# Input panels ahead of the first sample tile, inner tokens in one row, and meta parts first in their step

## The chip, the cores and the metric

The kernel runs on the eight cores of one Trainium2 chip. Each core has five engines that run their own instruction streams: TensorE (PE; its weight loads, PEld, lie beside the matmuls), VectorE (DVE), ScalarE (ACT), GpSimd (POOL) and SyncE (SP), which here issues most of the DMA transfers. The metric is device time in microseconds (us) of the slowest core; the time given for the kernel is the median of its runs.

## What is computed

One encoder layer runs on two batches with shared weights: a prompt of 2048 tokens and a sample of 512, each with the same 16 meta tokens put in front and dropped at the end. The width D is 1024. `_rms(x)` divides by the root of the mean square.

```
u = _rmsnorm(h, norm1_g);  z = u @ w_in                      # 1024 -> 1792
xa, gb, gc, xp, xf = z split as 384, 384, 384, 384, 256
a = gb * _short_conv(gc * xa, conv_w)                        # 3 taps along the tokens
p = _multiscale_pool(xp, pool_w, pool_scale)                 # mean of 2, 4, 8, 16 tokens minus self, @ pool_w
f = real part of fft2 over (tokens, 64 channels), 4 heads of xf
h = h + (concat(_rms(a), _rms(p), _rms(f)) * mix_g) @ w_out
gate, up = _rmsnorm(h, norm2_g) @ w_gate_up
h = h + (silu(gate) * up) @ w_down
y = _rmsnorm(h, final_g)[:, 16:]
```

## The kernel before

**Tiling.** Every core computes 322 output tokens in five arcs: four of the prompt (two run forward, two backward, as mirror images for the Fourier heads) and one of the sample, 64 tokens each and one more in two of them. Around each arc it takes neighbours for the convolution and the pool, 80 tokens an arc (`WIDE`), 400 columns in all (`COLS`). The own tokens lie transposed, 128 channels on the partitions and 400 columns, in eight blocks (`KD`) that come in four transfers (`load_own`, L398). The pool needs all 80 columns of an arc, XA and GATE_C the inner 68 (`CONV_W`, from column 6), GATE_B the inner 66; so those panels read five short runs out of each row.

**Precision.** Every matrix is split into a high and a low part (fp32r) and a product is three matmuls: high by high, low by high, high by low (`split_product`, L136 to L138). ScalarE makes the high part of a weight unit (128x1024, 0.52 MB; L543, `split_units`), VectorE the low part (L736). ScalarE also makes the high parts of the own tokens (L597), VectorE their low parts (L742).

**The input product.** w_in for the convolution and the pool is twelve panels of 128 outputs, each one weight unit and 24 matmuls, in the order `PANEL`: POOL 0, POOL 1, XA 0, GATE_C 0, GATE_B 0, POOL 2, XA 1, GATE_C 1, GATE_B 1, XA 2, GATE_C 2, GATE_B 2. They are called panels 0 to 11 below. Panel 1's matmuls stand in another order (L1008, L1011). A step of the loop over panels holds, on every engine, the panel and the side work that tables give to it. After panel 2 TensorE sums the squares of the own tokens over channels (L1059), from which ScalarE and VectorE take the root `rstd_in`; all scaling of the panels' results waits for it.

**The Fourier heads** need all tokens, not only the core's own. The tokens come as 21 tiles of 128x1024 (`load_tile`, L391): tiles 0 to 3 are the sample, tile 4 (`META_TILE`) the meta tokens, 5 to 20 the prompt. ScalarE squares a tile into a mean square (L551), GpSimd makes its root (`rms`, an add L455 and a power L457), ScalarE scales the tile's piece of the DFT table by it (L563), and TensorE multiplies (`tile`, L1051). The meta tile instead is split: ScalarE makes two high parts (L616), VectorE two low ones (`meta_low`, L831 and L834), and TensorE multiplies these parts (L1021) twice: once for the sample, after panel 6, and once for the prompt, after panel 7. `TILES` says which tiles are multiplied in which step, and `META_SPLIT` = 5 in which step the meta parts are made. Tile 0 alone stands ahead of panel 0.

**The pool.** VectorE writes `zp`, a pool panel times `rstd_in` (L784), into one of two buffers. GpSimd makes the windows in eight operations: a sum step (L473, L476, L479, L482) and a mean (L464) for each of four window sizes; roots of tiles stand between them where `TILES` puts them. VectorE subtracts self (L778), ScalarE and VectorE split the result (L620, L796).

**Banks.** The panels' results go to two PSUM banks in turn (panels 2 and 3 to two others), and a panel waits until VectorE has used what stood in its bank. So panel 7 waits until `zp` of pool panel 2, which is panel 5, is made.

**Queues and the start.** SP issues, in this order: tile 0, the first table piece, unit 0, the four pieces of `own`, unit 1, constants, units 2 and 3, then tiles and units in turn. ScalarE issues a small transfer of constants. Ahead of everything TensorE runs `WARM` = 13 matmuls of 512 columns on zeros (L990). After the twelve panels come the pool and Fourier products, `w_out`, the gate and up products, `w_down` and the final norm, all unchanged here.

## Time and profile before

| what | value |
|---|---|
| median of 3 runs | 421.44 us (421.21 to 445.12) |
| the profiled execution | 410.1 us |
| its span on the slowest core, core 2 | 408.1 us |
| spans of the eight cores | 403.4 to 408.1 us |
| PE, PEld busy on core 2 | 383.0 us (94%), 375.0 us (92%) |
| DVE, ACT, POOL busy | 230.3 us (56%), 183.1 us (45%), 88.3 us (22%) |
| DMA | 64.60 MB, mean 158 GB/s |
| the chain that ended last, by engine | PE 84%, DVE 6%, POOL 3%, DMA 2% |

The span runs from the first to the last instruction of a core; the profiled execution's own time is a little longer. The busy share is an average over the whole span. The page also cuts the span into 40 slices of 10.2 us; three of its rows are

```profile
PE   6999979999999999999999999999999999999920
PEclk9699989999999999999999999999999999999975
DMA  6998864885546323765454454545554466350006
```

where a digit is the busy share in tenths, for PEclk the granted clock of TensorE in tenths of full speed. TensorE is full from slice 2 to the last two, but for slice 6, and the clock is low in slice 2 and a little low in slice 6. In the rows further down a timeline gives start, duration, engine, line, operation, result and operand, the number of instructions put together, and in brackets how long the engine was idle before and what ended that.

### The profile page before, as it was taken

What the parts mean: (1) busy time and instruction counts of PE and PEld (TensorE: products, weight loads), DVE (VectorE), ACT (ScalarE), POOL (GpSimd) and SP (SyncE); (2) the same over time, 40 slices, a digit from 0 to 9 for tenths busy, and PEclk for the clock granted to TensorE, in tenths of its full rate; (3) what the DMA queues carried; (4) which work ended last, traced back from release to release, by engine and by line L of the source; (5) the groups of instructions that cost most, each with busy time, mean ns of one, the idle gap of its engine ahead of it and who ended that gap; (6) DMA issues with size and microseconds to landing.
All of it is one profiled execution on the core that took longest, in us unless ns stands there. A gap on an engine that the chain in (4) does not pass through costs nothing.

```text
span 408.1 us, 6323 instructions; the slowest of 8 cores (403.4 to 408.1 us)
## 1 busy us (share of the span) xinstructions
PE 383.0 (94%) x2538; PEld 375.0 (92%) x2538; DVE 230.3 (56%) x325; ACT 183.1 (45%) x296; POOL 88.3 (22%) x112
## 2 busy tenths in 40 slices
PE   6999979999999999999999999999999999999920
PEld 2899979999999999999999999999999999999910
DVE  0659864365976479876665656656564542332060
ACT  2786653566873367553425244252435332332110
POOL 0056984632100014211010101101010000000030
PEclk9699989999999999999999999999999999999975
DMA  6998864885546323765454454545554466350006
GB/s 179 318 327 284 296 227 144 211 266 142 164 136 190 108 65 107 196 200 166 145 155 155 141 152 131 150 152 153 157 131 128 111 162 165 121 162 3 2 32 97
DMA packets 20237, 64.60 MB, mean 158 GB/s; under 512 B 2160, under 2 KB 5488, under 8 KB 20208
## 3 DMA queue, kind: packets, MB, share of 16 engines
q1 hardware_dynamic: 19920, 63.78, 53.7%
q0 software_dynamic: 144, 0.39, 0.5%
q8 instruction: 20, 0.33, 0.3%
q10 hardware_dynamic: 144, 0.02, 0.1%
q14 instruction: 9, 0.07, 0.0%
HBM read 62.87 MB, written 1.32 MB: 157 GB/s over the span
## 4 chain that ended last, share of the span: by engine, by line
PE 84%; DVE 6%; POOL 3%; DMA 2%; issue 1%; ACT 1%; DVEq 0%; SPq 0%; POOLq 0%; ACTq 0%
PE bank L136 25%; PE bank L138 25%; PE bank L137 25%; PE bank L1051 7%; DMA w_raw_sb<-w_in_panels 2%; PE bank L1059 1%; POOL window_means_sb L464 1%; DVE w_lo_sb L736 1%; PE bank L1008 1%; PE bank L1021 1%; DVE sums_T_lo_sb L742 1%; DVE residual_sb L982 1%; ACT w_hi_sb L543 1%; POOL window_sums_sb L476 0%; POOL window_sums_sb L473 0%
## 5 line engine op out<-in xcount | busy, mean ns | idle before, releaser
L736 DVE TENSOR_TENSOR w_lo_sb<-w_raw_sb,w_hi_sb 128x1024 fp32r<-128x1024 f32 (+2 forms) x91 | 124.0, 1376 | 82.8 <-ACT w_hi_sb L543 82.7
L136 PE MATMUL bank<-v_hi_sb,w_hi_sb 128*128 128x322 f32 x352 | 109.7, 312 | 0.0
L138 PE MATMUL bank<-v_hi_sb,w_lo_sb 128*128 128x322 f32 x352 | 109.6, 311 | 0.0
L137 PE MATMUL bank<-v_lo_sb,w_hi_sb 128*128 128x322 f32 x352 | 109.5, 311 | 0.0
L543 ACT ACTIVATE w_hi_sb<-w_raw_sb 128x1024 fp32r<-128x1024 f32 (+2 forms) x91 | 91.9, 1028 | 3.1 <-DMA w_raw_sb<-w_in_panels 3.1
L137 PEld LDWEIGHTS bank<-v_lo_sb,w_hi_sb 128*128 128x128 f32 x352 | 66.5, 189 | 0.1
L138 PEld LDWEIGHTS bank<-v_hi_sb,w_lo_sb 128*128 128x128 f32 x352 | 66.5, 189 | 0.0
L136 PEld LDWEIGHTS bank<-v_hi_sb,w_hi_sb 128*128 128x128 f32 x352 | 66.3, 188 | 0.1
L136 PE MATMUL bank<-act_hi_sb,w_hi_sb 128*128 128x322 f32 x176 | 54.8, 311 | 0.0
L137 PE MATMUL bank<-act_lo_sb,w_hi_sb 128*128 128x322 f32 x176 | 54.7, 311 | 0.0
L138 PE MATMUL bank<-act_hi_sb,w_lo_sb 128*128 128x322 f32 x176 | 54.6, 310 | 0.0
L522 POOL TENSOR_TENSOR gate_up_product_sb<-silu_sb,up_sb 128x322 f32<-128x322 f32 x22 | 23.0, 1044 | 131.9 <-DVE up_sb L968 131.9
L701 ACT ACTIVATE silu_sb<-gate_sb 128x322 f32<-128x322 f32 x22 | 10.4, 474 | 86.9 <-DVE gate_sb L964 86.9
L1051 PEld LDWEIGHTS bank<-dft_table_scaled_sb,x_raw_sb 128*128 128x128 f32 x320 | 37.9, 194 | 3.8 <-ACT dft_table_scaled_sb L563 3.4
L1051 PE MATMUL bank<-dft_table_scaled_sb,x_raw_sb 128*128 128x130 f32 (+1 forms) x320 | 38.5, 279 | 2.5 <-ACT dft_table_scaled_sb L563 2.5
L137 PEld LDWEIGHTS bank<-act_lo_sb,w_hi_sb 128*128 128x128 f32 x176 | 33.3, 189 | 0.0
L136 PEld LDWEIGHTS bank<-act_hi_sb,w_hi_sb 128*128 128x128 f32 x176 | 33.2, 189 | 0.0
L138 PEld LDWEIGHTS bank<-act_hi_sb,w_lo_sb 128*128 128x128 f32 x176 | 33.2, 188 | 0.0
L136 PE MATMUL bank<-own_tokens_hi_sb,w_hi_sb 128*128 128x340 f32 (+2 forms) x88 | 31.3, 356 | 0.8 <-DVE own_tokens_lo_sb L742 0.8
L577 ACT ACTIVATE squares_sb<-residual_sb 128x322 f32<-128x322 f32 x16 | 7.5, 467 | 50.8 <-DVE residual_sb L976 50.8
L137 PE MATMUL bank<-own_tokens_lo_sb,w_hi_sb 128*128 128x340 f32 (+2 forms) x88 | 30.3, 344 | 0.0
L138 PE MATMUL bank<-own_tokens_hi_sb,w_lo_sb 128*128 128x340 f32 (+2 forms) x88 | 30.2, 343 | 0.0
(135 smaller groups left out, 505.8 us busy)
## 6 DMA issues: line engine op xcount, KB each, us to landing
w_raw_sb<-w_gu_panels SPq DMA_DIRECT2D x44, 512.0 KB, 4.3
w_raw_sb<-w_down_blocks SPq DMA_DIRECT2D x22, 512.0 KB, 4.5
x_raw_sb<-x_tiles SPq DMA_DIRECT2D x20, 512.0 KB, 6.5
w_raw_sb<-w_in_panels SPq DMA_DIRECT2D x12, 512.0 KB, 9.0
w_raw_sb<-w_out_panels SPq DMA_DIRECT2D x5, 512.0 KB, 4.2
own_tokens_sb<-own SPq DMA_DIRECT2D x4, 400.0 KB, 11.2
residual_sb<-residual SPq DMA_DIRECT2D x1, 1288.0 KB, 10.5
out<-residual_sb SPq DMA_DIRECT2D x4, 322.0 KB, 6.5
```

The lines of the kernel that those rows point to most:

```text
L136: pe.matmul(out, w[0], x[0], start=first, stop=False, skip_group_check=True)
L137: pe.matmul(out, w[0], x[1], start=False, stop=False, skip_group_check=True)
L138: return pe.matmul(out, w[1], x[0], start=False, stop=last, skip_group_check=True)
L464: return pool.tensor_tensor(win[rows, :, :], d[rows, :, at:at + ARC + 1], icnt[rows, :, :], ALU.mult)
L522: pool.tensor_tensor(prod[:, j % 2, :], silu[:, j % 2, :], up[:, j % 2, :], ALU.mult).then_inc(prod_made, 1)
L543: act.activation(w_hi[:, slot(u), 0:n], w_raw[:, u % RAW, 0:n], ACT.Copy).then_inc(w_hi_made, 1)
L577: act.activation(sq_slot(e, n), src, ACT.Square).then_inc(sq_made, 1)
L701: act.activation(silu[:, j % 2, :], gate[:, j % 2, :], ACT.Silu).then_inc(silu_made, 1)
L736: dve.tensor_tensor(w_lo[:, slot(u), 0:n], w_raw[:, u % RAW, 0:n], w_hi[:, slot(u), 0:n].bitcast(F32), ALU.subtract).then_inc(w_lo_made, 1)
L742: return dve.scalar_tensor_tensor(out=out, in0=src, scalar=gain, in1=hi.bitcast(F32), op0=ALU.mult, op1=ALU.subtract)
L982: dve.tensor_tensor(h1[:, m, :], h1[:, m, :], r_mix[:, 0, :], ALU.mult).then_inc(scaled_made, 1)
L1051: ins = pe.matmul(out, token_tile(t)[:, P * f:P * f + P], x_table[:, x_slot(t) % XTAB, 0:table_width(t)], start=t == 0 and f % 4 == 0, sto ...
```

## The change

**The start.** The four `own` pieces are first on SP's queue. Unit 0 is loaded in two halves by ScalarE's queue, and its high and low parts are made by halves; panel 0 begins with the first half. Units 1 to 3 follow `own`; tile 0 and the first table piece come behind unit 3. `WARM` is 34. Tile 0's products stand with tile 1's, after panel 3.

**The columns.** The host puts the inner 68 tokens of each arc first (340 columns, `NEAR`), and then the 6 before and the 6 behind of each arc. XA and GATE_C read one run of 340; GATE_B reads five runs of 66 with a stride of 68. `zp` and other scaled results are gathered back into arcs: `zp` in three writes, of 68, 6 and 6 columns an arc.

**GpSimd.** The roots of tiles 0 to 2 stand behind the sums of the own squares. Every later root stands one step earlier.

**The meta parts** are made first in step 5 on ScalarE and VectorE, ahead of the pooled parts, of the weight units and of `zp`; they stood last. ScalarE squares tiles 0 and 1 before the root of the own tokens, and tile 2 after table piece 0.

```diff
-WARM = 13
+WARM = 34
...
-                load_tile(0)
-                load_table(0)
-                load_unit(0)
-                load_own(0)
-                for i in range(1, 4):
-                    load_own(i)
-                load_unit(1)
-                sp.dma_start(cols[:, COL_ONES:COL_N], ...)
-                load_unit(2)
-                load_unit(3)
+                for i in range(4):
+                    load_own(i)
+                load_unit(1)
+                load_unit(2)
+                sp.dma_start(cols[:, COL_ONES:COL_N], ...)
+                load_unit(3)
+                load_tile(0)
+                load_table(0)
...
@@ GpSimd: roots of tiles
-                rms(0)
-
...
-                rms(1)
-                rms(2)
+                for t in range(3):
+                    rms(t)
...
-                        for t in TILES[s][i:i + 1]:
+                        for t in (TILES + [LAST_TILES[0:1]])[s + 1][i:i + 1]:
                             if 0 < t < XT - 2:
                                 rms(t + 2)
                         for q, first in windows:
                             window_step(q, first + i)
...
@@ ScalarE
+                act.dma_start(w_raw[:, 0, 0:D // 2], c["w_in_panels"][0, :, 0:D // 2]).then_inc(w_first_landed, 16)
+                act.dma_start(w_raw[:, 0, D // 2:D], c["w_in_panels"][0, :, D // 2:D]).then_inc(w_landed[0], 16)
...
-                square_tile(0)
-                scale_table(0)
-                split_units(0)
+                act.wait_ge(w_first_landed, 16)
+                act.activation(w_hi[:, 0, 0:D // 2], w_raw[:, 0, 0:D // 2], ACT.Copy).then_inc(w_first_hi_made, 1)
...
                     tiles(TILES[s])
+                    if s == META_SPLIT:
+                        meta_high()
                     if s - 1 in MINUS_AT[:-1]:
                         pool_high(MINUS_AT.index(s - 1))
                     split_units(SPLIT_TO[s])
                     if s == 0:
+                        square_tile(0)
+                        square_tile(1)
+                        take_root(N_IN, bank[:, IN_MS_BANK, 0:COLS], COLS, D)
+                        scale_table(0)
+                        square_tile(2)
                         scale_table(1)
-                        square_tile(2)
-                        take_root(N_IN, bank[:, IN_MS_BANK, 0:COLS], COLS, D)
                         scale_table(2)
-                    if s == META_SPLIT:
-                        meta_high()
...
@@ VectorE
-                    dve.tensor_tensor(zp[:, q % 2, :, :], arcs(work_bank(s)[:, 0:COLS], WIDE), r_arcs, ALU.mult)\
+                    out, z = zp[:, q % 2, :, :], work_bank(s)
+                    dve.tensor_tensor(out[:, :, CONV_LO:CONV_LO + CONV_W], near(z), near(r_in), ALU.mult).then_inc(zp_made, 1)
+                    dve.tensor_tensor(out[:, :, 0:CONV_LO], far(z)[:, :, 0:CONV_LO], far(r_in)[:, :, 0:CONV_LO], ALU.mult)\
                         .then_inc(zp_made, 1)
+                    dve.tensor_tensor(out[:, :, CONV_LO + CONV_W:WIDE], far(z)[:, :, CONV_LO:FAR_W],
+                                      far(r_in)[:, :, CONV_LO:FAR_W], ALU.mult).then_inc(zp_made, 1)
...
+                    if s == META_SPLIT:
+                        meta_low()
                     split_units(SPLIT_TO[s])
                     if s - 1 in MINUS_AT[:-1]:
                         pool_low(MINUS_AT.index(s - 1))
...
-                    if s == META_SPLIT:
-                        meta_low()
...
@@ TensorE
+                    kind, n = PANEL[s][0], (COLS, NEAR, NEAR, ARCS * GATE_W)[PANEL[s][0]]
+                    out = work(work_of(s), n)
+                    if kind == GATE_B:
+                        out = arcs(out, GATE_W)
+                        own = lambda k: [near(x[:, k, :])[:, :, OWN - CONV_LO:OWN - CONV_LO + GATE_W] for x in (xT_hi, xT_lo)]
+                    else:
+                        own = lambda k: [x[:, k, 0:n] for x in (xT_hi, xT_lo)]
...
-                tile(0)
                 for s in range(PANELS):
                     panel(s)
...
+def near_first():
+
+    at = np.arange(COLS).reshape(ARCS, WIDE)
+    inner = (np.arange(WIDE) >= CONV_LO) & (np.arange(WIDE) < CONV_LO + CONV_W)
+    return np.concatenate([at[:, inner].reshape(-1), at[:, ~inner].reshape(-1)])
```

**The order on SP's queue at the start.** `x_raw_sb` is a token tile, `w_raw_sb` a weight unit, `dft_table_sb` a piece of the DFT table, and `xN` counts equal transfers in a row. Before:

```order
L391 DMA x_raw_sb<-x_tiles 128x1024
L395 DMA dft_table_sb<-table 128x512
L384 DMA w_raw_sb<-w_in_panels 128x1024
L398 DMA own_tokens_sb<-own 128x2x400 x4
L384 DMA w_raw_sb<-w_in_panels 128x1024
L408 DMA constant_columns_sb<-columns 128x453
L384 DMA w_raw_sb<-w_in_panels 128x1024 x2
L391 DMA x_raw_sb<-x_tiles 128x1024
```

And in the changed kernel:

```order
L400 DMA own_tokens_sb<-own 128x2x400 x4
L386 DMA w_raw_sb<-w_in_panels 128x1024 x2
L407 DMA constant_columns_sb<-columns 128x453
L386 DMA w_raw_sb<-w_in_panels 128x1024
L393 DMA x_raw_sb<-x_tiles 128x1024
L397 DMA dft_table_sb<-table 128x512
L393 DMA x_raw_sb<-x_tiles 128x1024
```

Tile 0 and the table piece went from the head to behind unit 3, and unit 0 is no longer on this queue.

**The order on GpSimd in the windows of pool panel 0.** Sum steps and means alternate; L455 and L457 are a tile's root (add, then power). Before:

```order
L473 TENSOR_TENSOR window_sums_sb<-z_pool_sb 128x5x79 [waits zp_made,ones_landed,x_rstd_made]
L464 TENSOR_TENSOR window_means_sb<-window_sums_sb,constant_columns_sb 32x325 [waits pool_step]
L476 TENSOR_TENSOR window_sums_sb<-window_sums_sb 128x5x77 [waits pool_step]
L464 TENSOR_TENSOR window_means_sb<-window_sums_sb,constant_columns_sb 32x325 [waits pool_step]
L479 TENSOR_TENSOR window_sums_sb<-window_sums_sb 128x5x73 [waits pool_step]
L464 TENSOR_TENSOR window_means_sb<-window_sums_sb,constant_columns_sb 32x325 [waits pool_step]
L455 TENSOR_TENSOR tile_mean_sq_eps_sb<-tile_mean_sq_sb,constant_columns_sb 128x1 [waits x_squared,pool_step]
L457 TENSOR_TENSOR tile_rstd_sb<-tile_mean_sq_eps_sb,constant_columns_sb 128x1 [waits x_eps_added]
L482 TENSOR_TENSOR window_sums_sb<-window_sums_sb 32x5x65 [waits x_rstd_made]
L464 TENSOR_TENSOR window_means_sb<-window_sums_sb,constant_columns_sb 32x325 [waits pool_step]
```

In the changed kernel:

```order
L473 TENSOR_TENSOR window_sums_sb<-z_pool_sb 128x5x79 [waits zp_made,ones_landed,x_rstd_made]
L464 TENSOR_TENSOR window_means_sb<-window_sums_sb,constant_columns_sb 32x325 [waits pool_step]
L455 TENSOR_TENSOR tile_mean_sq_eps_sb<-tile_mean_sq_sb,constant_columns_sb 128x1 [waits x_squared,pool_step]
L457 TENSOR_TENSOR tile_rstd_sb<-tile_mean_sq_eps_sb,constant_columns_sb 128x1 [waits x_eps_added]
L476 TENSOR_TENSOR window_sums_sb<-window_sums_sb 128x5x77 [waits pool_step]
L464 TENSOR_TENSOR window_means_sb<-window_sums_sb,constant_columns_sb 32x325 [waits pool_step]
L455 TENSOR_TENSOR tile_mean_sq_eps_sb<-tile_mean_sq_sb,constant_columns_sb 128x1 [waits x_squared,pool_step]
L457 TENSOR_TENSOR tile_rstd_sb<-tile_mean_sq_eps_sb,constant_columns_sb 128x1 [waits x_eps_added]
L479 TENSOR_TENSOR window_sums_sb<-window_sums_sb 128x5x73 [waits pool_step]
L464 TENSOR_TENSOR window_means_sb<-window_sums_sb,constant_columns_sb 32x325 [waits pool_step]
```

Two roots (of tile 3 and of the meta tile) now stand among the first six operations, where one (of tile 3) stood behind them; the meta tile's root stood behind the last mean.

**The order on VectorE in step 5**, from the pooled result of pool panel 0 on (`bank` is a PSUM bank with a panel's result, `meta_parts_sb` and `meta_table_scaled_sb` the meta tile's parts). Before:

```order
L778 TENSOR_TENSOR pooled_sb<-window_means_sb,z_pool_sb 128x130 [waits windowed]
L778 TENSOR_TENSOR pooled_sb<-window_means_sb,z_pool_sb 128x64
L778 TENSOR_TENSOR pooled_sb<-window_means_sb,z_pool_sb 128x128
L736 TENSOR_TENSOR w_lo_sb<-w_raw_sb,w_hi_sb 128x1024 [waits w_hi_made]
L796 TENSOR_TENSOR pooled_lo_sb<-pooled_sb,pooled_hi_sb 128x322 [waits p_hi_made]
L784 TENSOR_TENSOR z_pool_sb<-bank,rstd_in_sb 128x400 [waits pooled_made,work_done]
L831 TENSOR_TENSOR meta_parts_sb<-x_meta_sb,meta_parts_sb 32x1024 [waits meta_hi_made]
L834 SCALAR_TENSOR_TENSOR meta_table_scaled_sb<-dft_table_sb,tile_rstd_sb,meta_table_scaled_sb 32x388 [waits table_scaled]
```

In the changed kernel:

```order
L782 TENSOR_TENSOR pooled_sb<-window_means_sb,z_pool_sb 128x128
L840 TENSOR_TENSOR meta_parts_sb<-x_meta_sb,meta_parts_sb 32x1024 [waits meta_hi_made]
L843 SCALAR_TENSOR_TENSOR meta_table_scaled_sb<-dft_table_sb,tile_rstd_sb,meta_table_scaled_sb 32x388 [waits table_scaled]
L740 TENSOR_TENSOR w_lo_sb<-w_raw_sb,w_hi_sb 128x1024 [waits w_hi_made]
L804 TENSOR_TENSOR pooled_lo_sb<-pooled_sb,pooled_hi_sb 128x322 [waits p_hi_made]
L789 TENSOR_TENSOR z_pool_sb<-bank,rstd_in_sb 128x5x68 [waits pooled_made,work_done]
L790 TENSOR_TENSOR z_pool_sb<-bank,rstd_in_sb 128x5x6
L792 TENSOR_TENSOR z_pool_sb<-bank,rstd_in_sb 128x5x6
```

The two low parts of the meta tile moved ahead of a weight unit, the pooled low part and `zp` of pool panel 2.

## Rows read from the trace of the kernel before

**Rows 1.** Cores: us from first to last instruction, mean granted TensorE clock.
```profile
core 0: 403.4 us, clock 0.983
...
core 2: 408.1 us, clock 0.969
```

**Rows 2.** TensorE's timeline, core 2, 0 to 66 us: start, us, what, [idle before].
```profile
1.20 5.73 PE L990 MATMUL bank<-window_means_sb 128*128 128x512 bf16 x13 [1.20 <-DVE window_means_sb L727]
9.46 2.92 PE L1051 MATMUL bank<-dft_table_scaled_sb,x_raw_sb 128*128 128x128 f32 x16 [2.53 <-ACT dft_table_scaled_sb L563]
13.17 0.67 PE L136 MATMUL bank<-own_tokens_hi_sb,w_hi_sb 128*128 128x400 f32 x1 [0.80 <-DVE own_tokens_lo_sb L742]
...
19.48 0.39 PE L1008 MATMUL bank<-own_tokens_hi_sb,w_hi_sb 128*128 128x400 f32 x1
...
27.88 0.83 PE L1059 MATMUL bank<-square_sums_sb,constant_columns_sb 128*128 128x400 f32 x2
...
33.19 1.95 PE L1051 MATMUL bank<-dft_table_scaled_sb,x_raw_sb 128*128 128x128 f32 x16
34.90 0.42 PE L136 MATMUL bank<-own_tokens_hi_sb,w_hi_sb 128*128 128x330 f32 x1
...
53.45 1.11 PE L1021 MATMUL bank<-meta_table_scaled_sb,meta_parts_sb 96*128 96x128 f32 x8 [2.66 <-DVE meta_table_scaled_sb L834]
54.39 0.38 PE L136 MATMUL bank<-own_tokens_hi_sb,w_hi_sb 128*128 128x340 f32 x1
...
59.84 1.90 PE L1021 MATMUL bank<-meta_table_scaled_sb,meta_parts_sb 96*128 96x130 f32 x16
...
65.11 0.40 PE L136 MATMUL bank<-own_tokens_hi_sb,w_hi_sb 128*128 128x330 f32 x1
```

**Rows 3.** Windows: busy PE, PEld, DVE, ACT, POOL; clock; DMA share; GB/s.
```profile
16.00:18.00 2.00, 2.00 (x9) 1.99 (x8) 1.14 (x3) 1.12 (x2) 0.00 (x0) 0.68 1.02 356
56.00:58.00 2.00, 2.00 (x9) 2.00 (x8) 0.49 (x1) 2.00 (x5) 1.82 (x3) 0.50 0.61 147
```

**Rows 4.** ScalarE's timeline, core 2: the landings of `own` and of unit 1.
```profile
11.73 1.15 ACT L597 ACTIVATE own_tokens_hi_sb<-own_tokens_sb,constant_columns_sb 128x400 fp32r<-128x400 f32 x2 [0.59 <-DMA own_tokens_sb<-own]
...
18.31 1.06 ACT L543 ACTIVATE w_hi_sb<-w_raw_sb 128x1024 fp32r<-128x1024 f32 x1 [0.28 <-DMA w_raw_sb<-w_in_panels]
```

**Rows 5.** TensorE's timeline, core 3: the warm-up.
```profile
1.20 4.38 PE L990 MATMUL bank<-window_means_sb 128*128 128x512 bf16 x13 [1.20 <-DVE window_means_sb L727]
```

**Rows 6.** TensorE's timeline, core 2: panels 5 and 6, columns 400 and 340.
```profile
41.05 0.34 PE L136 MATMUL bank<-own_tokens_hi_sb,w_hi_sb 128*128 128x400 f32 x1
...
44.32 0.35 PE L136 MATMUL bank<-own_tokens_hi_sb,w_hi_sb 128*128 128x400 f32 x1
...
47.16 0.33 PE L136 MATMUL bank<-own_tokens_hi_sb,w_hi_sb 128*128 128x340 f32 x1
...
49.64 0.33 PE L136 MATMUL bank<-own_tokens_hi_sb,w_hi_sb 128*128 128x340 f32 x1
```

**Rows 7.** GpSimd's timeline, core 2: the windows of pool panel 0.
```profile
33.88 1.67 POOL L473 TENSOR_TENSOR window_sums_sb<-z_pool_sb 128x395 f32<-128x395 f32 x1 [4.32 <-DVE z_pool_sb L784]
...
40.97 0.81 POOL L464 TENSOR_TENSOR window_means_sb<-window_sums_sb,constant_columns_sb 32x325 f32<-32x325 f32 x1
...
42.12 0.67 POOL L457 TENSOR_TENSOR tile_rstd_sb<-tile_mean_sq_eps_sb,constant_columns_sb 128x1 f32<-128x1 f32 x1
...
43.84 1.67 POOL L464 TENSOR_TENSOR window_means_sb<-window_sums_sb,constant_columns_sb 32x325 f32<-32x325 f32 x1
```

**Rows 8.** VectorE's timeline, core 2, behind those windows.
```profile
45.54 0.63 DVE L778 TENSOR_TENSOR pooled_sb<-window_means_sb,z_pool_sb 128x130 f32<-128x130 f32 x3 [0.17 <-POOL window_means_sb L464]
47.66 1.82 DVE L736 TENSOR_TENSOR w_lo_sb<-w_raw_sb,w_hi_sb 128x1024 fp32r<-128x1024 f32 x1 [1.49 <-ACT w_hi_sb L543]
...
50.45 0.56 DVE L784 TENSOR_TENSOR z_pool_sb<-bank,rstd_in_sb 128x400 f32<-128x400 f32 x1
...
52.32 1.07 DVE L834 SCALAR_TENSOR_TENSOR meta_table_scaled_sb<-dft_table_sb,tile_rstd_sb,meta_table_scaled_sb 32x388 fp32r<-32x388 f32 x1
```

More of the change, by code:

```diff
@@ L49 @@
 CONV_LO, CONV_W = 6, 68
+NEAR = ARCS * CONV_W
+FAR_W = WIDE - CONV_W
 GATE_W = 66
@@ L238, in build @@
         arcs = lambda a, n: a.rearrange("p (a n) -> p a n", n=n)
-        r_arcs = arcs(r_in[:, :], WIDE)
-        r2_arcs = arcs(r_in2[:, :], WIDE)
+        near, far = lambda a: arcs(a[:, 0:NEAR], CONV_W), lambda a: arcs(a[:, NEAR:COLS], FAR_W)
         slot = lambda u: u % SPLIT
@@ L399, in load_own @@
                         .then_inc(own_landed[i], 16)
+                for i in range(4):
+                    load_own(i)
+                load_unit(1)
+                load_unit(2)
+                sp.dma_start(cols[:, COL_ONES:COL_N], c["columns"][:, COL_ONES:COL_N]).then_inc(ones_landed, 16)
+                load_unit(3)
                 load_tile(0)
                 load_table(0)
[L403 to L410 removed]
                 for t in range(1, META_TILE):
@@ L469, in window_step @@
                     if i == 0:
-                        pool.wait_ge(zp_made, q + 1)
+                        pool.wait_ge(zp_made, 3 * q + 3)
                         if q:
@@ L507, in _ @@
                             window_step(q, first + i)
-                for t in LAST_TILES[:-2]:
+                for t in LAST_TILES[1:-2]:
                     rms(t + 2)
@@ L804, in read_conv @@
                         dve.tensor_tensor(xa2[:, :, :], arcs(src[:, 0:ARCS * CONV_W], CONV_W),
-                                          r2_arcs[:, :, CONV_LO:CONV_LO + CONV_W], ALU.mult).then_inc(xa_made, 1)
+                                          near(r_in2), ALU.mult).then_inc(xa_made, 1)
                         return
@@ L822, in read_conv @@
                                                                     in1=taps[:, a0:a1, :], op0=ALU.mult, op1=ALU.add))
-                        chain.step(dve.tensor_tensor(taps[:, :, :], taps[:, :, :], r_arcs[:, :, OWN:OWN + ARC + 1], ALU.mult))
+                        chain.step(dve.tensor_tensor(taps[:, :, :], taps[:, :, :], near(r_in)[:, :, OWN - CONV_LO:OWN - CONV_LO + ARC + 1],
+                                                     ALU.mult))
                         return
@@ L837, in meta_low, with first_low @@
                         .then_inc(meta_lo_made, 1)
-                split_units(0)
+                def first_low(half, hi_made, made):
+                    part = slice(half * D // 2, (half + 1) * D // 2)
+                    dve.wait_ge(hi_made, 1)
+                    dve.tensor_tensor(w_lo[:, 0, part], w_raw[:, 0, part], w_hi[:, 0, part].bitcast(F32), ALU.subtract)\
+                        .then_inc(made, 1)
+                first_low(0, w_first_hi_made, w_first_lo_made)
                 for k in range(KD):
+                    if k == 2:
+                        first_low(1, w_hi_made, w_lo_made)
                     dve.wait_ge(own_hi_made, k + 1)
@@ L999, in panel @@
                     u = unit_of_panel(s)
-                    pe.wait_ge(*((w_hi_made, u + 1) if s == 1 else (w_lo_made, u + 1)))
-                    lo, n = ((0, WIDE), (CONV_LO, CONV_W), (CONV_LO, CONV_W), (OWN, GATE_W))[PANEL[s][0]]
-                    out = arcs(work(work_of(s), ARCS * n), n)
-                    own = lambda k: [arcs(x[:, k, :], WIDE)[:, :, lo:lo + n] for x in (xT_hi, xT_lo)]
+                    pe.wait_ge(*((w_first_lo_made, 1) if s == 0 else (w_hi_made, u + 1) if s == 1 else (w_lo_made, u + 1)))
+                    kind, n = PANEL[s][0], (COLS, NEAR, NEAR, ARCS * GATE_W)[PANEL[s][0]]
[5 more added lines that the diff above has]
+                        own = lambda k: [x[:, k, 0:n] for x in (xT_hi, xT_lo)]
                     if s == 1:
@@ L1015, in panel @@
                                 pe.wait_ge(own_lo_made, k + 1)
+                            if s == 0 and k == KD // 2:
+                                pe.wait_ge(w_lo_made, 1)
                             ins = split_product(pe, out, unit(u, k), own(k), k == 0, k == KD - 1)
@@ L1069, in _ @@
                         for t in TILES[s]:
-                            if t > 0:
-                                tile(t)
+                            tile(t)
                             if t == TILES[LAST][0]:
@@ L1319 @@
         residual = np.concatenate([sequences[which][at % len(sequences[which])] for which, at in own])
-        inputs.append(dict(shared, own=asc(tokens.T).reshape(KD, P, COLS), residual=asc(residual.T).reshape(KD, P, TOK),
+        inputs.append(dict(shared, own=asc(tokens[near_first()].T).reshape(KD, P, COLS), residual=asc(residual.T).reshape(KD, P, TOK),
                            table=table, split_constants=rc, columns=cc))
```

12 lines of the change are left out of this document (7 added, 5 removed).

## The prediction

> **What bounds the kernel now.** I read the cores first, then TensorE's timeline on the slowest core, then its clock by stage, and last the engines that TensorE waits for. The cores end between 403.4 and 408.1 us and core 2 is the slowest [rows 1]; all that follows is core 2 unless it says otherwise. Its profiled execution took 410.1 us, 2.0 more than the span.
>
> TensorE is the bound nearly everywhere. From panel 8 (65.11 us) on it runs almost without a gap, and the change touches little there. The losses lie before that, and the reader should see three in the timeline [rows 2]. First, the start: 13 warm-up matmuls end at 6.93 us, then 2.53 us of waiting, the products of tile 0, 0.80 us of waiting, and panel 0 only at 13.17 us; panel 1 starts at 19.48 us. Second, 2.66 us of waiting for the meta tile's low parts, ahead of the row at 53.45 us. Third, what follows that wait: panel 7 runs from 54.39 to 59.84 us, 5.45 us, because the clock row of 56 to 58 us reads 0.50, which is the 1.2 GHz level [rows 3]; it fell behind those 2.66 us of idle.
>
> **What the start becomes.** The change puts the four pieces of `own` first on SP's queue, moves unit 0 in two halves to ScalarE's queue, and puts tile 0 and the first table piece behind unit 3. Transfers land in the order of their bytes. Before, 0.52 MB (tile 0), 0.26 (table), 0.52 (unit 0) and 0.41 (first `own` piece) make 1.72 MB at the landing that ScalarE takes up at 11.73 us; three more pieces and unit 1 make 3.47 MB at 18.31 us [rows 4]. That is 3.76 us per MB. Now the last `own` piece is at 0.52 + 4 x 0.41 = 2.16 MB, so it lands at 11.73 + 0.44 x 3.76 = 13.4 us, and unit 1 is at 2.69 MB, so 15.4 us. From unit 1's landing to panel 1 it took 19.48 - 18.31 = 1.17 us, so panel 1 can start at 16.55 us, 2.9 earlier.
>
> Two other things could hold panel 1. The warm-up: 512 columns at 1.2 GHz are 0.427 us, so 13 take 5.55 at that level; core 2's took 5.73, but core 3's took 4.38 [rows 2, 5], so there the clock rose within them. If it rises on core 2 with the 13th, the other 21 take 0.213 each (512 columns at 2.4 GHz) and the warm-up ends at 6.93 + 4.5 = 11.4 us. Panel 0's 24 matmuls at 0.182 (18 of 400 columns took 44.32 - 41.05 = 3.27 us [rows 6]) are 4.4 us, so it ends at 15.8 us. The last `own` piece: 13.4 us, two high copies of 1.15 us in all [rows 4], about as much for the low parts behind them: also about 15.8 us. Both are 0.7 us ahead of 16.55. If the clock never rose in the warm-up, it would end at 1.2 + 34 x 0.44 = 16.2 us and panel 1 would start at 20.6, 4.1 later than I take; core 3 speaks against it.
>
> No row shows two large transfers on two queues at once. If ScalarE's queue cost SP's nothing, unit 1 would be at 2.16 MB, 13.4 us, and panel 0's end at 15.8 would bind: 0.8 us better. I take the shared pace, since SP's queue alone already filled the 16 engines (share 1.02, 356 GB/s, at 16 to 18 us [rows 3]). The Trainium skill says on its page "DMA: Bandwidth & Descriptors", section "Issuing engines are not separate DMA queues", that transfers started by different engines run on the same 16 DMA engines and interleave. By that rule the sum below stands at 415.3; without it, it would be 414.5. The share of 1.02 agrees with it.
>
> **Tile 0, and the rows of inner tokens.** Tile 0's products now stand behind panel 3: a tile there takes 34.90 - 33.19 = 1.71 us [rows 2], added. A panel of 340 columns in five runs took 49.64 - 47.16 = 2.48 us for 15 matmuls, 0.1653 each, while 400 columns in one run took 0.1817, which is 15 ns over 400 columns at 2.4 GHz [rows 6]. In one run 340 should take 0.1417 + 0.015 = 0.1567, so 8.6 ns less, times 24 is 0.21 us for a panel, times six panels (XA and GATE_C) 1.2 us. The bounds are 0 (no gain from one run) and 1.2. GATE_B's three panels stay in five runs, with a stride of 68 in place of 80; between 0 and 0.6 (three times 0.21) worse, I take 0.1, since the runs keep their length.
>
> **The meta wait.** VectorE makes the meta tile's low parts behind the pool's windows. GpSimd's window work for panel 0 begins at 33.88 and ends at 43.84 + 1.67 = 45.51 us; VectorE subtracts at 45.54 [rows 7, 8]. The sum of squares that starts this chain moves from 27.88 by 2.9 (start) and 0.2 (panel 2); `zp` in three writes in place of one costs about 0.2. So the windows begin at 31.0. They take 11.63 us as before, plus the meta tile's root, now between two of them: an add and a power, from 40.97 + 0.81 = 41.78 to 42.12 + 0.67 = 42.79, 1.0 us [rows 7]. End 43.6 us. The subtraction takes 0.63, then the low parts come at once: from 50.45 + 0.56 = 51.01 to 52.32 + 1.07 = 53.39, 2.4 us [rows 8]. They are made at 46.6 us. TensorE arrives without the wait at 53.45 - 2.66 = 50.79, less 2.9, plus 1.7 (tile 0), less 0.6 (panels 2, 3 and 6), at 49.0 us. The wait of 2.66 us goes, with 2.4 us to spare. With it the half clock of panel 7: 24 x 0.1653 = 4.0 us in place of 5.45, so 1.4 less. ScalarE's two meta copies, ahead of the pooled high part now, need the meta root only, which is made before the third window step; they lie under the windows.
>
> What is late next is `zp` of pool panel 2 (panel 5): panel 7 writes to panel 5's bank and waits until `zp` is made from it. It stood ahead of the meta parts and now stands behind them, a `w_lo` and a `pooled_lo`. Before, 45.54 + 0.63 = 46.17 to 50.45 were 4.3 us, 1.49 of them a wait for ScalarE's high part [rows 8]. So `zp` is finished between 46.6 + 2.8 + 0.8 = 50.2 us and, if that wait stays, 51.7 us. Panel 7 is due at 49.0 + 0.94 (53.45 to 54.39, [rows 2]) = 49.9. A new wait of 0 to 1.8 us; I take 0.3, since ScalarE's part is no longer behind the meta root.
>
> **The sum.** -2.9 (start) + 1.7 (tile 0) - 1.2 (one run) + 0.1 (GATE_B) - 2.7 (meta wait) - 1.4 (half clock) + 0.3 (new wait) = -6.1 us. Core 2's span goes from 408.1 to 402.0 and its execution from 410.1 to 404.0. The median of the runs shown is 421.44, 11.3 above the profiled one; I carry the same 6.1 over: 415.3 us, 1.5% less. A difference of 2%, 8.4 us here, is about what a measurement of this kernel can tell from no change.
>
> **Rivals.** (a) The chain through GpSimd becomes the bound. The same window product took 0.81 us in one place and 1.67 in another [rows 7]. Four of the eight operations run at the short price; at the long one the windows end 4 x 0.86 = 3.4 us later, `zp` with them, and panel 7 waits up to 3.7 us, perhaps with the clock down again (1.4): a gain of 1.0 to 4.5, 417 to 420.5 us. For it: the new margin at panel 7 is near nothing. Against it: VectorE's work beside the windows stays the same. The Trainium skill's "GPSIMD Engine Reference", section "1. Specifications", says that GpSimd shares its SBUF interfaces with VectorE and contends with instructions of two SBUF inputs. By that rule every window step beside a VectorE weight split runs at the long price and the time is the 420 end of this case; the two prices agree with it.
>
> (b) The slowest core gains more than core 2 does. Core 0 ended at 403.4 us with a mean clock of 0.983 against 0.969 [rows 1], so half clock and arrivals explain part of the spread. If the change makes all cores alike, the slowest is a core like 0, which has no half clock to win back: 403.4 - (6.1 - 1.4) = 398.7, 9.4 below 408.1: 412 us. For it: the change removes what differs between cores. Against it: the ends also spread in the output's last transfers, which it leaves alone.
>
> (c) Slower than before, by the clock alone. Panel 0 may run in bits, as each `own` piece lands, with a gap ahead of panel 1; if TensorE falls to 1.2 GHz there and stays there up to panel 4, every us of work done takes two. 6.1 us are used up once 12.2 us of the stretch run at that level, and it decides from there; all of 16.6 to 33.3 us at half clock would give 415.3 + 16.7 = 432 us. For it: 2.5 us of idle dropped the clock twice. Against it: the gaps that I work out are below 1 us each.
>
> **How the numbers follow.** The forecast, a gain of 4.6 to 7.9 us (413.5 to 416.8), has 0.60; (a) 0.20; (b) 0.16; (c) 0.04. The range takes in the upper half of (b) and most of (a): 411.8 to 419.0. Faster by over 2% is (b) for the most part, 0.17; slower by over 2% is part of (c), 0.03; within 2% the rest, 0.80.
>
> **What would show it.** Panel 1 at 16 to 17 us with the clock at 2.4 GHz from panel 0 on; tile 0 and tile 1 together behind panel 3; XA and GATE_C matmuls 0.157 us apart; windows ending near 43.6 us; no wait ahead of the sample's meta products near 49 us, and full clock in panel 7; at most half a us of waiting ahead of panel 7; panel 8 at about 59.2 us in place of 65.11, and from there the same distance to the end but for 0.3. The prediction is wrong if `own` or unit 1 lands as late as before, if the clock is low in panels 0 to 3, or if `zp` of panel 2 or the sample's copies come over 1 us late.

## The result: 421.13 us beside 421.39, and a clock that fell

| | before | changed |
|---|---|---|
| median | 421.39 us (4 runs, 421.21 to 445.12) | 421.13 us (4 runs, 420.93 to 423.0) |
| profiled execution | 410.1 us | 421.3 us |
| span, slowest core | 408.1 us | 419.3 us |
| PE busy | 383.0 us (94%) | 400.9 us (96%) |

The two medians are alike, and the comparison gives 1.0284, 95% interval [1.0254, 1.0314]. Of the kernel before, the comparison takes undisturbed executions, near 409.5 us by that ratio (421.1 / 1.0284), some 12 us below that median, while the changed kernel had none in which all cores kept their clock. The forecast was 415.3, with 411.8 to 419.0 as its range, so it missed.

The cores of the changed kernel, which answer to [rows 1] (span, mean granted TensorE clock):

```profile
core 0: 399.5 us, clock 0.983
core 1: 399.5 us, clock 0.985
core 2: 418.0 us, clock 0.914
core 3: 419.3 us, clock 0.912
core 4: 398.4 us, clock 0.985
core 5: 399.1 us, clock 0.986
core 6: 418.1 us, clock 0.912
core 7: 418.3 us, clock 0.914
```

Four cores end at 398 to 400 us, 4 to 9 us ahead of before; the other four, in the pairs 2, 3 and 6, 7, end at 418 to 419 with a mean clock of 0.91. So the kernel did become faster, and lost it again on some cores. Where it lost it is read from the windows of a fallen core, core 3 (busy PE, PEld, DVE, ACT, POOL, granted clock, DMA share, GB/s), the answer to [rows 3]:

```profile
18.00:20.00 2.00, 2.00 (x12) 2.00 (x12) 0.83 (x1) 2.00 (x5) 1.79 (x3) 0.95 1.07 272
20.00:22.00 2.00, 2.00 (x12) 2.00 (x11) 2.00 (x2) 2.00 (x4) 1.76 (x1) 0.81 0.90 300
178.00:180.00 2.00, 2.00 (x14) 2.00 (x14) 2.00 (x4) 0.00 (x0) 1.25 (x1) 0.81 0.74 227
180.00:182.00 2.00, 2.00 (x15) 2.00 (x13) 0.51 (x2) 1.83 (x4) 0.47 (x1) 0.88 0.96 236
```

The granted clock falls to 0.81 between 18 and 20 us and comes back between 180 and 182. 0.81 of 2.4 GHz is 1.95 GHz, between the two levels that [rows 3] and the page showed. TensorE was busy without a gap when it fell and when it rose. Core 0 in the same execution keeps 1.00:

```profile
20.00:22.00 2.00, 2.00 (x14) 2.00 (x13) 1.88 (x3) 1.70 (x3) 0.86 (x2) 1.00 0.97 339
160.00:162.00 2.00, 2.00 (x15) 2.00 (x14) 1.10 (x2) 0.87 (x2) 1.45 (x1) 1.00 0.79 172
```

On core 0, TensorE's timeline answers to [rows 2] (start, duration, what, idle before):

```profile
1.20 10.22 PE L1009 MATMUL bank<-window_means_sb 128*128 128x512 bf16 x34 [1.20 <-DVE window_means_sb L731]
...
16.11 0.34 PE L1031 MATMUL bank<-own_tokens_hi_sb,w_hi_sb 128*128 128x400 f32 x1
...
48.28 1.00 PE L1046 MATMUL bank<-meta_table_scaled_sb,meta_parts_sb 96*128 96x128 f32 x8
49.12 0.37 PE L138 MATMUL bank<-own_tokens_hi_sb,w_hi_sb 128*128 128x340 f32 x1
...
52.44 0.32 PE L138 MATMUL bank<-own_tokens_hi_sb,w_hi_sb 128*128 128x340 f32 x1
...
52.90 1.90 PE L1046 MATMUL bank<-meta_table_scaled_sb,meta_parts_sb 96*128 96x130 f32 x16
...
58.18 0.40 PE L138 MATMUL bank<-own_tokens_hi_sb,w_hi_sb 128*128 128x330 f32 x1
```

The three losses of before are gone: panel 1 starts at 16.11 us in place of 19.48 (core 2 of before, [rows 2]), the sample's meta products at 48.28 without a wait, panel 7 at 49.12 at full clock, panel 8 at 58.18 in place of 65.11. Different cores stand beside each other here, but the means over all eight say the same of panel 1: 18.96 us before, 16.11 now. On core 2, which fell, the same places read:

```profile
15.85 0.35 PE L1031 MATMUL bank<-own_tokens_hi_sb,w_hi_sb 128*128 128x400 f32 x1
...
52.09 1.17 PE L1046 MATMUL bank<-meta_table_scaled_sb,meta_parts_sb 96*128 96x128 f32 x8
...
57.34 2.24 PE L1046 MATMUL bank<-meta_table_scaled_sb,meta_parts_sb 96*128 96x130 f32 x16
```

It has the same start, then arrives at the meta products 3.8 us later than core 0.

### The profile page after: what moved, and what is told of

It reads as the page before. It is cut to its first block, busy times and chain, and to the rows that moved or that the text cites. A ratio compares the mean times of both kernels' runs of the same rounds, so it can differ in the third digit from the quotient of the medians.

```text
span 419.3 us, 6375 instructions; the slowest of 8 cores (398.4 to 419.3 us)
## 1 busy us (share of the span) xinstructions
PE 400.9 (96%) x2559; PEld 391.0 (93%) x2559; DVE 230.4 (55%) x332; ACT 183.1 (44%) x297; POOL 89.0 (21%) x112
## 4 chain that ended last, share of the span: by engine, by line
PE 93%; DMA 2%; DVE 2%; ACT 0%; DVEq 0%; ACTq 0%; issue 0%
PE bank L138 27%; PE bank L139 26%; PE bank L140 26%; PE bank L1076 10%; DMA w_raw_sb<-w_in_panels 2%; PE bank L1084 1%; PE bank L1046 1%; PE bank L1031 1%; DVE residual_sb L1001 1%; PE bank L1034 0%; DVEq L377 0%; DVE w_lo_sb L852 0%; ACT w_hi_sb L596 0%; DVE own_tokens_lo_sb L746 0%; DVE residual_sb L998 0%
## 5 line engine op out<-in xcount | busy, mean ns | idle before, releaser
L740 DVE TENSOR_TENSOR w_lo_sb<-w_raw_sb,w_hi_sb 128x1024 fp32r<-128x1024 f32 (+1 forms) x90 | 122.9, 1379 | 60.2 <-ACT w_hi_sb L543 60.0
L543 ACT ACTIVATE w_hi_sb<-w_raw_sb 128x1024 fp32r<-128x1024 f32 (+1 forms) x90 | 90.8, 1028 | 0.0
L139 PEld LDWEIGHTS bank<-v_lo_sb,w_hi_sb 128*128 128x128 f32 x352 | 67.6, 192 | 0.1
L140 PEld LDWEIGHTS bank<-v_hi_sb,w_lo_sb 128*128 128x128 f32 x352 | 67.6, 192 | 0.0
L138 PEld LDWEIGHTS bank<-v_hi_sb,w_hi_sb 128*128 128x128 f32 x352 | 67.4, 191 | 0.1
L1076 PE MATMUL bank<-dft_table_scaled_sb,x_raw_sb 128*128 128x130 f32 (+1 forms) x320 | 44.5, 308 | 0.0
L1076 PEld LDWEIGHTS bank<-dft_table_scaled_sb,x_raw_sb 128*128 128x128 f32 x320 | 44.0, 223 | 0.4
```

The costliest lines, as they stand in the source:

```text
L138: pe.matmul(out, w[0], x[0], start=first, stop=False, skip_group_check=True)
L139: pe.matmul(out, w[0], x[1], start=False, stop=False, skip_group_check=True)
L140: return pe.matmul(out, w[1], x[0], start=False, stop=last, skip_group_check=True)
L543: act.activation(w_hi[:, slot(u), 0:n], w_raw[:, u % RAW, 0:n], ACT.Copy).then_inc(w_hi_made, 1)
L740: dve.tensor_tensor(w_lo[:, slot(u), 0:n], w_raw[:, u % RAW, 0:n], w_hi[:, slot(u), 0:n].bitcast(F32), ALU.subtract).then_inc(w_lo_made, 1)
L1076: ins = pe.matmul(out, token_tile(t)[:, P * f:P * f + P], x_table[:, x_slot(t) % XTAB, 0:table_width(t)], start=t == 0 and f % 4 == 0, sto ...
```

## The experiments

A "fall" below is an execution in which at least two cores have a mean clock 0.03 or more under the others' and some 12 us or more of extra span. The times and ratios are of the executions without a fall; the kernel before ran beside each of them on the same chip, at medians of 409 to 410 us.

**The kernel before, its parts, and the warm-up.** The first four:

e1: nothing is edited.

> The kernel before, unchanged, to see the granted clock of each core in many executions. Theory 1 (the 0.81 clock is set off by the new start): all cores stay near a mean clock of 0.97 and the time is near 410 us. Theory 2 (the 0.81 clock comes to this program in most executions, and the profiled execution of before happened to miss it): most executions lie near 421 us, with a mean clock near 0.92 on some or all cores, as in the changed kernel.

e2 and later e11:

```diff
-WARM = 34
+WARM = 13
```

> The changed kernel with 13 warm-up matmuls in place of 34, so that TensorE idles between the warm-up and panel 0 and runs panel 0 or 1 at half clock, as before. Theory 1: no 0.81 stretch, mean clock 0.97 to 0.98, 401 to 405 us. Theory 2 and theory 3 (the rows of inner tokens in one run draw more and set it off): 0.81 for some 160 us all the same, 420 to 423 us.

e3, the changed kernel with the old start (unit 0 whole and on SP's queue, and the squares and roots of tiles 0 to 2 in their old places, belong to it):

```diff
-WARM = 34
+WARM = 13
...
-                for i in range(4):
+                load_tile(0)
+                load_table(0)
+                load_unit(0)
+                load_own(0)
+                for i in range(1, 4):
                     load_own(i)
                 load_unit(1)
...
+                tile(0)
                 for s in range(PANELS):
                     panel(s)
```

> The changed kernel with the whole start of before (13 warm-ups, tile 0 first, unit 0 on SP's queue), keeping the columns and the meta order. Theory 1: no 0.81 stretch, about 403 us (410.1 less 2.7 for the meta wait, 1.4 for the half clock, 1.2 for the rows, and so on). Theory 2 and theory 3: 0.81 for some 160 us, about 423 to 426 us.

e4 and later e10, the kernel before with one line changed:

```diff
-WARM = 13
+WARM = 34
```

> The kernel before with 34 warm-up matmuls and nothing else changed. Tile 0 is then late by what the warm-up outlasts its data, 11.5 in place of 9.46 us. Theory 1: 0.81 clock from about 20 us on, 420 to 430 us. Theory 2: the same mix as the kernel before. Theory 3: no 0.81 stretch, 408 to 412 us.

Measured: e1 408.72 us, no fall in 12 executions, so the kernel before is a 409 us kernel; its 421 was not its usual time. e2 403.58, ratio 0.9859 [0.9834, 0.9884], no fall in 4. e3 403.4 to 404.7, 0.9875 [0.9849, 0.9901], one fall in 5. e4 408.93, 0.9988 [0.9974, 1.0002], no fall in 12. Theory 2, that most executions of before are near 421 us, is out on this chip, where 2 of the 23 runs of before fell. Theory 3 is out too: the new columns are in e2 and e3, and one of their 9 executions fell. Theory 1 foretold e2 and e3; but it wanted falls in e4, and e4 shows that 34 warm-ups alone bring neither a fall nor a gain. They hardly move panel 1: its mean start over the eight cores is 18.49 us in e4 and 18.41 in e10, beside 18.51 in e1 and 18.96 in the profile of before. The wait for the meta parts stands as before, 2.58 to 2.69 us on every core of e4 and e10 (here e10, TensorE's timeline, core 5):

```profile
18.34 0.45 PE L1008 MATMUL bank<-own_tokens_hi_sb,w_hi_sb 128*128 128x400 f32 x1
...
52.39 1.97 PE L1021 MATMUL bank<-meta_table_scaled_sb,meta_parts_sb 96*128 96x128 f32 x8 [2.66 <-DVE meta_table_scaled_sb L834]
```

**The changed kernel again, the start alone, the start and the columns, and 24 warm-ups.**

e5 is the changed kernel. e6 is the kernel before with the hunks of the start alone (own tokens first, unit 0 in halves on ScalarE's queue, tile 0 behind panel 3, the squares and roots of tiles 0 to 2 as in the changed kernel, 34 warm-ups). e7 takes back the order of the meta parts and the roots:

```diff
-                        for t in (TILES + [LAST_TILES[0:1]])[s + 1][i:i + 1]:
+                        for t in TILES[s][i:i + 1]:
...
-                    if s == META_SPLIT:
-                        meta_low()
                     split_units(SPLIT_TO[s])
...
+                    if s == META_SPLIT:
+                        meta_low()
```

e8 is the changed kernel with `WARM = 24`.

> The changed kernel itself once more, beside the three others of this call. Theory A (TensorE without a break from the warm-up on, with all of the change behind it, sets off the 0.81 clock): most cores fall to 0.81 near 20 us, mean clock 0.91, 418 to 423 us. Theory B (the 0.81 clock belonged to the chip and the hour of the first runs, and would have come to the kernel before there too): mean clock 0.98, 400 to 402 us.

> The kernel before with the new start alone (34 warm-up matmuls, own tokens and unit 0 first, tile 0 behind panel 3), old columns and old meta order. Theory A: 0.81 from about 20 us, 422 to 430 us. Theory B: 1.2 us better than before by the start less tile 0 (2.9 - 1.7), 407 to 408.5 us.

> The changed kernel with the tile roots and the meta parts in their old places; new start and new columns stay. Theory A: 0.81 as in the changed kernel, since it sets in long before the meta parts, 420 to 428 us. Theory B: the changed kernel plus the meta wait and its half clock, 400.5 + 2.7 + 1.4 = 404.6 us, between 403 and 407.

> The changed kernel with 24 warm-up matmuls in place of 34: they end near 9.3 us, so TensorE idles for 3 us ahead of panel 0. Theory A: the break keeps the 0.81 clock away, 401 to 404 us. Theory B: the same 401 to 404 us, and the changed kernel beside it 400 to 402.

Measured: e5 402.8 to 403.0 us in three executions, 0.9838 [0.9817, 0.9858], and three falls (423.9 to 446.7). e6 0.9944 [0.9922, 0.9966], 406.0 to 408.1, and three falls of 7, so a fall needs neither the columns nor the meta order. e7 0.9938 [0.9919, 0.9958], 406.6 to 407.8, one fall of 6. e8 0.9864 [0.9844, 0.9884], 404.09, none of 4. So the change itself is worth 1.6% here (1.6 to 1.8% over e5, e9, e13 and e18), made of these parts: start and tile 0 bring 2.3 us (0.56% of 409.6), the columns 0.2 more, the meta order 4.1 more (0.9938 to 0.9838). Each interval is some 0.9 us wide to either side, so the 0.2 can't be told from nothing, nor from the 1.2 that was worked out. A part of the columns' gain ran into the wait that only the meta order takes away: it is 1.46 to 1.55 us over the cores of e6 and 1.84 to 2.17 over those of e7, some 0.6 longer, as much as the three shorter panels ahead of it were to save. Here are e6, core 0, and e7, core 7:

```profile
51.12 1.11 PE L1035 MATMUL bank<-meta_table_scaled_sb,meta_parts_sb 96*128 96x128 f32 x8 [1.50 <-DVE meta_table_scaled_sb L837]
```

```profile
50.85 1.11 PE L1045 MATMUL bank<-meta_table_scaled_sb,meta_parts_sb 96*128 96x128 f32 x8 [2.15 <-DVE meta_table_scaled_sb L843]
```

**Counting falls on one chip.**

e9 is the changed kernel, e10 is e4 and e11 is e2 again, e12 is the changed kernel with `WARM = 44`.

> The changed kernel once more, as the control of this call, to count the executions in which cores fall to 0.81. Theory A (TensorE without a break at full clock from the warm-up into the first panels makes the fall likelier): in about half of its executions, as in the call before (3 of 6); the others at 402 to 404 us, and 0.98 to 0.99 of before. Theory B (the fall is a matter of the chip and comes to every kernel alike): as often as in the other three of this call.

> The kernel before with 34 warm-up matmuls, beside the changed kernel on one chip. It has full clock from the warm-up on too, but tile 0's short matmuls and a wait of 1 us between the warm-up and panel 0. Theory A: no fall to 0.81 or in less than 1 execution of 6, 408 to 410 us. Theory B: as often as the changed kernel.

> The changed kernel with 13 warm-up matmuls, beside the changed kernel on one chip: 3 us of idle ahead of panel 0 and some 7 us at half clock. Theory A: no fall to 0.81 or in less than 1 execution of 6, 403 to 404.5 us, 0.986 of before. Theory B: as often as the changed kernel.

> The changed kernel with 44 warm-up matmuls: they end near 13.5 us, so that panel 0 starts 2 us late and runs without the short waits for the pieces of the own tokens. Theory A: the fall to 0.81 in half of the executions or more; the others about 1.3 us above the changed kernel (panel 1 at 13.5 + 4.4 = 17.9 in place of 16.1 to 16.6), 404 to 405 us. Theory B: as often as the other three.

Measured: e9 401.1 to 402.5 us, 0.9819 [0.9796, 0.9842], one fall of 5. e10 408.3 to 410.7, 1.0011 [0.9993, 1.0028], one of 12. e11 403.76, 0.9867 [0.9846, 0.9887], none of 5. e12 403.46, 0.9865 [0.9846, 0.9885], none of 6. None of the 17 runs of before fell. e12 speaks against theory A: TensorE runs there without a break too. e11's price is the half clock in panel 0 (0.50 from 10 to 18 us on core 3), which follows 3.95 us of idle:

```profile
9.92 0.67 PE L138 MATMUL bank<-own_tokens_hi_sb,w_hi_sb 128*128 128x400 f32 x1 [3.95 <-DVE own_tokens_lo_sb L746]
...
19.07 0.34 PE L1031 MATMUL bank<-own_tokens_hi_sb,w_hi_sb 128*128 128x400 f32 x1
```

**The number of warm-ups, and the order of running.**

e13 and e18 are the changed kernel; of the same kernel, e14 has 44 warm-ups, e15 and e17 have 30, e16 has 39.

> The changed kernel with its 34 warm-up matmuls, as the control of this call. Theory A (the new start with full clock and no break makes the fall to 0.81 likelier): in a third of its executions or more; the others at 401 to 403 us, 0.98 of before. Theory B (the falls are a matter of the chip alone): as often as the kernel before here.

> The changed kernel with 44 warm-up matmuls, again beside 34. Theory A: falls as often as with 34, since here too nothing breaks TensorE's work; the 0 of 6 of the call before was chance. Theory C (what makes the fall likelier is that real panels begin at full clock as early as 11.5 us; with 44 they begin at 13.5): none or 1 of its executions. Undisturbed 402.8 to 404 us, 1.3 above the changed kernel.

> The changed kernel with 30 warm-up matmuls, which end near 10.6 us: 0.9 us of idle more ahead of the rest of panel 0, at full clock or with some us at half clock. Theory A and theory C: fewer falls than with 34 if the clock drops for a while, as many if it doesn't. Undisturbed 401.5 to 404 us.

> The changed kernel with 39 warm-up matmuls, which end near 12.5 us. Theory A: falls as often as with 34. Theory C: between 34 and 44, about 1 execution in 6. Undisturbed 401.5 to 403 us: panel 0 is then held by the warm-up and ends near 16.9, panel 1 about 0.5 us later than with 34.

> The changed kernel with 30 warm-up matmuls, now ahead of the changed kernel in the call, since so far 34 always ran first. Theory D (the count of 34 itself, by where it puts panel 0, makes the fall likelier): no fall to 0.81, 401.5 to 403 us. Theory E (whichever kernel runs first in a call falls): falls in a third of its executions or more.

> The changed kernel with 34, second in the call. Theory D: falls in a third of its executions or more. Theory E: none or 1. The executions without a fall at 401.5 to 403 us, 0.98 of before, as in the three calls before.

Measured: e13 402.3 to 402.7 us, 0.9836 [0.9812, 0.986], three falls of 6. e14 403.51, 0.9853 [0.9832, 0.9874], none of 5. e15 402.45, 0.983 [0.9808, 0.9851], none of 4. e16 402.5, 0.9835 [0.9815, 0.9855], none of 4. Then in the turned order: e17 402.15, 0.9836 [0.9821, 0.9851], none of 5; e18 402.0 to 403.0, 0.984 [0.9822, 0.9857], one of 5. None of the 19 runs of before beside them fell.

Leaving out the first four, the changed kernel fell in 8 of 22 executions with 34 warm-ups; with 13, 24, 30, 39 and 44 it fell in none of 37. If all counts were alike, the chance that all 8 falls lie in the 22 would be 1 in some 7,000. Kernels that fell have an execution or two more, which raises the share of 34 a little, but not from none. Two things weaken that number. The counts did not all run on each chip: taken for each group that ran side by side, and multiplied, the chance is 1 in some 1,900. And theory D was named when 7 of the 8 falls had been seen; the one group that ran after it has 1 of 5 with 34, under the third that it asked for, and 0 of 5 with 30, which decides nothing.

Theory E is out: 30 did not fall when it ran first, and 34 did when it ran second. Theories A and C are not borne out: with 30 and 39 TensorE works at full clock from the warm-up into the panels as with 34 (on every core of e17 and e16; one core of e15 fell to 0.54), and panel 1 starts at 15.54 to 17.17 us over the cores of e17 and e16, yet neither fell. Theory D is what is left, but it names a count, not a cause, and by where it puts panel 0 it is hard to hold: over the cores the 34 end between 10.0 and 11.7 us (the result's profile and e9's) and the 30 between 9.2 and 10.8 (e15, e17), so the places overlap. Nor is 34 needed: e3, with the old start and 13, fell in one of 5, and before in three of 83. And theory B is not out as a share of the cause: in the runs of the result all four of the changed kernel fell and all four listed of before took 421 us or more, so the chip or the hour counts too. Why 34 fell where 30 and 39 didn't, or whether it was chance in part, stays open.

**A version to prefer on these runs.** With 30 warm-ups the changed kernel takes 402.15 and 402.45 us, 0.983 to 0.9836 of before, as fast as the changed kernel when that keeps its clock, and without a fall in 9 executions, where 34 fell in 4 of 11 on the same chip. More executions would have to show that it stays so.

## Why the prediction was wrong, step by step

**The step that failed** is the last of the sum: "I carry the same 6.1 over: 415.3 us". The 6.1 us were of an execution without a fall; the median of 421.44 was not one. All 83 executions of before in the experiments, on four chips and e1's among them, lie between 407.8 and 411.5 us but for three, which fell. What its runs near 421.3 were can only be argued, since their records by core are not at hand: a fallen execution of before took 421.88 and one of e10 421.10, with two cores at 0.90 and 0.91. The 445.12 lies near the 446.23 and 446.86 of before in which four cores ran at a mean of 0.80 to 0.83. The 11.3 us between median and profile stood in the text and should have been read as another condition of the clock, not as an offset.

**In a fallen execution little of the gain was seen.** Falls differ in length, up to 446 us in before and in the changed kernel; but where a pair fell to a mean of 0.90 to 0.915, it ended at much the same time whatever the kernel: at 417 to 422 us in the changed kernel, 418 to 420 in e6, 419 in e7, 418 to 419 in e10, 419 to 420 in before, of which there is only one such execution. Undisturbed, these kernels end up to 7 us apart. VectorE's timeline on core 2 suggests a reason:

```profile
45.61 0.61 DVE L843 SCALAR_TENSOR_TENSOR meta_table_scaled_sb<-dft_table_sb,tile_rstd_sb,meta_table_scaled_sb 32x388 fp32r<-32x388 f32 x1
```

The meta parts are made by 46.22 us, and TensorE comes for them at 52.09; on core 0 it is 45.63 and 48.28. The slack is 5.9 us in place of 2.6, and VectorE's matching operation took the same 0.61 us on both cores. The 3.2 us more would have hidden the wait of 2.66 us, and with it the half clock, in the kernel before: some 4 of the 7 us. That is argued, not shown: there is no profile of before in a fallen execution.

**The start: right in size, bound by the other limit.** The warm-up ended at 11.42 us on core 0, as worked out (11.4). Panel 1 was foretold at 16.55 and started at 15.42 to 17.12 over the cores. But unit 1 came at 14.33 on core 2 (ScalarE's timeline; 14.31 to 14.97 on the four cores on which ScalarE waited for it), not at 15.4, so that panel 0's end held panel 1, which the text had priced at 0.8 us better. The landing lies between the shared pace (15.4) and free queues (13.4): of the Trainium skill's rule that queues interleave on the same 16 engines ("DMA: Bandwidth & Descriptors", "Issuing engines are not separate DMA queues"), the trace bears out a part. Start with tile 0 was -1.2 in the sum; e3 against e5 gives -1.5 (0.9875 and 0.9838, on two chips) and e6 -2.3, the first within the intervals of it, the second just outside its own.

```profile
14.33 1.06 ACT L543 ACTIVATE w_hi_sb<-w_raw_sb 128x1024 fp32r<-128x1024 f32 x1 [0.40 <-DMA w_raw_sb<-w_in_panels]
```

**The rows: right.** Panel 7 on core 0 takes 3.32 us from its first to its 22nd matmul (49.12 to 52.44), 0.158 each, where 0.1567 was foretold and [rows 6] had 0.1653.

**The meta wait: right, with more to spare.** Windows were to begin at 31.0 and to end at 43.6; core 0 has 30.36 and 43.08, the last mean still at the long price of 1.68 us. The meta parts were to be made at 46.6 and were at 45.63. TensorE was to come at 49.0 and came at 48.28, without a wait. The half clock in panel 7 is gone (1.00 on core 0 from 48 to 53 us). e7 against e5 prices the step at -4.1 us; -2.7, -1.4 and +0.3 make -3.8.

```profile
30.36 0.84 POOL L473 TENSOR_TENSOR window_sums_sb<-z_pool_sb 128x395 f32<-128x395 f32 x1 [0.50 <-DVE z_pool_sb L792]
...
41.40 1.68 POOL L464 TENSOR_TENSOR window_means_sb<-window_sums_sb,constant_columns_sb 32x325 f32<-32x325 f32 x1
```

```profile
43.10 0.64 DVE L782 TENSOR_TENSOR pooled_sb<-window_means_sb,z_pool_sb 128x130 f32<-128x130 f32 x3 [0.17 <-POOL window_means_sb L464]
...
45.02 0.61 DVE L843 SCALAR_TENSOR_TENSOR meta_table_scaled_sb<-dft_table_sb,tile_rstd_sb,meta_table_scaled_sb 32x388 fp32r<-32x388 f32 x1
...
46.80 0.49 DVE L804 TENSOR_TENSOR pooled_lo_sb<-pooled_sb,pooled_hi_sb 128x322 fp32r<-128x322 f32 x1
...
47.73 0.18 DVE L792 TENSOR_TENSOR z_pool_sb<-bank,rstd_in_sb 128x30 f32<-128x30 f32 x1
```

**The new wait at panel 7: mis-sized.** 0.3 was taken, 0 was measured. `zp` of pool panel 2 was finished at 47.91, not at 50.2 to 51.7: from the meta parts on it took 2.28 us where 2.8 and 0.8 were worked out, and VectorE's wait of 1.49 us for ScalarE [rows 8] went away.

**The sum.** -6.1 us was foretold; undisturbed executions give -6.5 to -7.4 (409.1 to 410.1 beside 0.9819 to 0.984). The gain lies where it was foretold, ahead of panel 8: the mean over the eight cores of panel 8's start is 65.4 us in the profile of before and 64.9 in e1's, and 57.9 to 58.7 in those of e5, e9, e13 and e18, where 59.2 was foretold; from there to the end it is 341.4 and 341.1 us, and 340.8 to 341.6. On e5's core 2, undisturbed and the core of [rows 2], the sample's meta products come without a wait and panel 8 at 57.92:

```profile
48.02 1.00 PE L1046 MATMUL bank<-meta_table_scaled_sb,meta_parts_sb 96*128 96x128 f32 x8
...
57.92 0.40 PE L138 MATMUL bank<-own_tokens_hi_sb,w_hi_sb 128*128 128x330 f32 x1
```

So the sum held up to its last step, with the new wait at 0. That the cores become alike, rival (b), came true in part: in the profiles of e5, e9, e13 and e18 the spans lie within 398 and 401 us, where [rows 1] had 403.4 to 408.1; but the executions gained 7, not the 9.4 of that case.

**Rival (a)** did not come: the windows ended on time, at 43.08 on core 0. **Rival (c)**, slower by the clock alone, is what was measured, with another mechanism. It spoke of 1.2 GHz after a gap; the fall was to 0.81 and came in gapless work. Its chance of 0.04 rested on "the gaps that I work out are below 1 us each", which guards against the one level only.

The Trainium skill ("TensorE: Matmul & The Clock Gate", section "Seeing it yourself") tells of a limiter that takes a whole die to 13/16 of the clock, 1.95 GHz. The level agrees with the 0.81 here. So does the die in three executions, of 446.23 and 446.86 us (before) and 446.7 (e5), in which all four cores of one die have a mean of 0.80 to 0.83. In the profiled execution it does not: cores 2 and 3 fell while 0 and 1 beside them kept 1.00. The measurement decides: here a fall can take a pair as well as a die.

## What to carry to other kernels

Before a gain that was worked out from one profiled execution is put on a median, ask whether both ran at the same clock; a median that is 3% above the profile is a sign that they did not. A gain made of waits for other engines can be worth less in an execution in which TensorE itself is slowed, so such a change may have two values. And a warm-up is worth trying at several lengths: 30, 34 and 39 matmuls gave the same time here but, as far as 9, 22 and 4 executions can tell, not the same share of falls.

## What was not expected of the hardware

The granted clock has a level between half and full: 0.81. In the profiled execution two pairs of cores took it, at 18 to 20 us, and held it for some 160 us with TensorE busy throughout; in others it was one pair, a whole die, or (420.97 and 420.93 us) all eight cores. It cost less than the level says: from the sample's to the prompt's meta products core 2 took 5.25 us (52.09 to 57.34) and core 0 4.62 (48.28 to 52.90), a ratio of 1.14 where 1 / 0.81 is 1.23. And in the experiments the changed kernel fell with 34 warm-up matmuls in 8 of 22 executions and with five other counts in none of 37, for a reason that is still open.
